# Two tiles of a chunked delta-rule recurrence in each step, with parked activations and moved conditioning loads

## What was changed

Two tiles go through each step together (`pair(i)`, four of them, written out, no loop on any engine). Each step of a level handles the four heads of the two tiles: twice the matmuls, and copies and additions of twice the columns in as many instructions as one tile had. In the chunk loop d, u, state and outputs of both tiles stand side by side. The conditioning product is cut into quarters of a slab (`late_piece`, four matmul groups of 256 columns); `fill` puts eight quarters between the levels and sixteen into the chunk loop. Each pair takes three groups (six slabs); four groups (eight slabs) are done before, in the LoRA and key-norm loops of the kk stage. The wide product of the short sequences with their states (L1333), which DVE masked and reduced (L1871, L1875), becomes 32 small matmuls over masked columns (arm). v is turned by plain matmuls straight from z, without the padded copy on ACT.

The room for the doubled buffers is xT's: x is stored to device memory (x_park) in the w_in stage, and loaded back after the recurrence, ahead of w_uk. The order of some preparation moves: POOL and DVE do elementwise of the next pair within the chunk loop, ACT does it ahead of the first copy of d and after the third.

```diff
@@ SP
+            sp.wait_ge(h_prompt, KT)
+            sp.wait_ge(h_sample, KT)
+            sp.dma_start(x_park, x_home[:, :]).then_inc(x_parked, 16)
...
+            load_late(0)
+            load_late(1)
             sp.wait_ge(last_out, 7)
...
+            load_late(2)
+            load_late(3)
             sp.wait_ge(lora_mm, 2 * RT)
+            states_in(0)
+            for L in range(4, 2 * GAP_GROUPS + 2):
+                load_late(L)
+            for i in range(PAIRS):
+                if i + 1 < PAIRS:
+                    sp.wait_ge(pe_pair, i * PE_N + PE_S0)
+                    states_in(i + 1)
+                for n in range(2 * PAIR_GROUPS):
+                    L = 2 * (GAP_GROUPS + PAIR_GROUPS * i) + 2 + n
+                    if L < N_LATE:
+                        load_late(L)
+                if i + 1 < PAIRS:
+                    states_out(i)
...
+            states_out(PAIRS - 1)
+            sp.wait_ge(state_out, 16 * 17 * PAIRS)
+            sp.wait_ge(pe_pair, PAIRS * PE_N)
+            sp.dma_start(x_home[:, :], x_park).then_inc(x_back, 16)
@@ PE, before the recurrence
+            def late_piece(L, x, b):
+                s, c, ks = LATE_SLOTS[L % 2], slice(256 * (x % 2), 256 * (x % 2) + 256), range(4 * (x // 2), 4 * (x // 2) + 4)
+                if x == 0:
+                    pe.wait_ge(slab_in[s], late_ready(L))
...
+                if j == 1:
+                    late_turn(0, bank[7])
+                    late_slab(2, bank[7])
+                if j == 4:
+                    late_slab(3, bank[7])
...
             for j in range(RT):
                 wait(pe, kk_sq, j + 1)
-                if j >= 2:
-                    wait(pe, kk_nrm, j - 1)
-                pe.matmul(bank[6 + j % 2][:, 0:NTOK], blk, sq[:, j % 2, :], start=True, stop=True).then_inc(kk_mm, 1)
+                if j:
+                    wait(pe, kk_nrm, j)
+                pe.matmul(bank[6][:, 0:NTOK], blk, sq[:, j % 2, :], start=True, stop=True).then_inc(kk_mm, 1)
+                if j in (0, 4):
+                    late_turn(1 + j // 4, bank[7])
+                if j % 2 == 0:
+                    late_slab(4 + j // 2, bank[7])
@@ PE, a pair: levels
+                    if n == 2:
+                        act_done(ACT_S0)
+                        for u in range(2):
+                            for s in range(NS):
+                                for h in range(2):
+                                    mm = pe.matmul(bank[h][0:64, 64 * u:64 * u + 64], arm[u][H[h], 64 * s:64 * s + 64],
+                                                   s0t[H[h], u, s // 2, 64 * (s % 2):64 * (s % 2) + 64], start=(u == 0 and s == 0), stop=False)
+                        mm.then_inc(pe_pair, 1)
+                        fill(2, 3)
...
+                for n in range(5):
+                    for h in range(2):
+                        pe.wait_ge(e_nt, i * 10 + 2 * n + h + 1)
+                        pe.wait_ge(e_t, i * 12 + 2 * n + h + 1)
...
+                    between(n)
+                    for h in range(2):
+                        pe.wait_ge(e_y, i * 10 + 2 * n + h + 1)
...
+                    fill(*((0, 1), (1, 2), (3, 4), (5, 6), (7, 8))[n])
@@ PE, a pair: chunk loop
+                for c in range(NCH):
...
+                    if c == 0:
+                        turn(0)
+                    else:
+                        fill(*((12, 14), (16, 18), (22, 24))[c - 1])
+                    pe.wait_ge(e_d, i * NCH + c + 1)
...
+                    if c + 1 < NCH:
+                        delta_keys(c + 1).then_inc(p_x, 1)
+                    if c < 3:
+                        fill(*((8, 10), (14, 16), (18, 20))[c])
+                    pe.wait_ge(e_u, i * NCH + c + 1)
...
+                    if c == 0:
+                        bonus(0)
+                        fill(10, 12)
...
+                    if c == 2:
+                        dve_done(DVE_SN0)
+                        turn_states(0, bank[5])
+                        dve_done(DVE_BON1)
+                        sample_states(1, bank[7])
+                        fill(20, 22)
@@ ACT, a pair
+                late_copy(group, bank[6])
+                if i + 1 < PAIRS:
+                    elementwise(2 * i + 2)
+                for c in range(NCH):
@@ DVE, a pair: chunk loop
+                    if c == 1:
+                        if i + 1 < PAIRS:
+                            elementwise(2 * i + 2)
+                            scan(2 * i + 3)
+                        sample_states(0, bank[5])
+                        bonus(1)
+                if i + 1 < PAIRS:
+                    elementwise(2 * i + 3)
```

More of the change, by code:

```diff
@@ L966, in _ @@
                 if j == 0:
-                    elementwise(0, 0)
-            tile(0, 0)
-            tile(1, 1)
-            with act.Fori(1, RT // 2 - 1) as i:
-                for u in range(2):
-                    tile(i * 2 + u, u)
-            tile(RT - 2, 0)
-            tile(RT - 1, 1, False)
+                    elementwise(0)
+                if j in (3, 7):
+                    late_copy(2 + j // 4, bank[7])
+            elementwise(1)
+            for i in range(PAIRS):
+                pair(i)
             def gn_squares(j):
@@ L1356, in tile @@
[L1356 to L1369 removed]
+                        dve_done(DVE_NTS)
@@ new lines, in pair, with delta_keys @@
+                        mm.then_inc(p_inc, 1)
+                    fill(*((0, 1), (1, 2), (3, 4), (5, 6), (7, 8))[n])
+                def delta_keys(c):
+                    r = slice(CH * (c % 2), CH * (c % 2) + CH)
+                    for u in range(2):
+                        for h in range(2):
+                            mm = pe.matmul(bank[h][r, 64 * u:64 * u + 64], ar[64:128, 2 * u + h, c, 0:CH], uv[64:128, u, c, H[h]], start=(u == 0), stop=(c == 0 and u == 1))
+                    return mm
@@ new lines, in bonus, with sample_states, turn_states @@
+                def bonus(u):
+                    pe.wait_ge(ew_rk, 2 * i + u + 1)
+                    pe.matmul(bank[7][:, 0:NTOK], blk, rkk[:, u, :], start=True, stop=True).then_inc(pe_pair, 1)
+                def sample_states(u, b):
+                    pe.wait_ge(e_uve, 2 * i + u + 1)
+                    for h in range(2):
+                        mm = pe.matmul(b[H[h], :], bks[0:64, u, H[h]], uve[0:64, h, :], start=True, stop=True)
+                    mm.then_inc(pe_pair, 1)
+                def turn_states(u, b):
+                    for q in range(4):
+                        tr = pe.transpose(b[:, q * P:(q + 1) * P], s0t[:, u, q, :], ident)
+                    tr.then_inc(pe_pair, 1)
@@ L1387, in tile @@
+                dve_done(DVE_OS)
                 for c in range(NCH):
@@ L1430, in tile @@
-                wait(pe, mod_ready, j * 2 + (N_G0 + 2))
-                wait(pe, e_st, j * NCH + NCH)
-                pe.transpose(bank[5][0:64, 0:P], st[:, (NCH - 1) % 2, :], ident).then_inc(pe_tile, 1)
-            pairs(pe, tile)
-            pe.wait_ge(act_tile, (RT - 1) * ACT_N + ACT_STT)
+                    if c == 0:
+                        mm = delta_keys(0)
+                    else:
+                        pe.wait_ge(p_x, i * (NCH - 1) + c)
+                        pe.wait_ge(e_st, 8 * i + 2 * c)
+                        for u in range(2):
+                            for h in range(2):
+                                mm = pe.matmul(bank[h][r, 64 * u:64 * u + 64], abr_[u][H[h], 0, tok], st[H[h], (c - 1) % 2, u, :], start=False, stop=(u == 1))
@@ new lines, in pair @@
+                    mm.then_inc(p_u, 1)
+                    if c + 1 < NCH:
[3 more added lines that the diff above has]
+                    pe.wait_ge(e_u, i * NCH + c + 1)
+                    for u in range(2):
+                        for h in range(2):
+                            mm = pe.matmul(bank[4][H[h], 256 + 64 * u:320 + 64 * u], bkT[:, u, c, H[h]], uv[:, u, c, H[h]], start=True, stop=True)
@@ L1884, in tile @@
[L1884 to L1892 removed]
+                ch.mark(dve.tensor_tensor(ts_t[0:32], ts_t[0:32], bcast(const[0:32, C_ID:C_ID + 32], 4), ALU.add))
```

907 lines of the change are left out of this document (466 added, 441 removed).

## The computation

```python
m = silu(c) @ w_ada + b_ada            # shift1, scale1, gate1, shift2, scale2, gate2; w_ada is 2048 x 12288
h = x * (1 + scale1) + shift1
P = h @ w_in
# RWKV-7 group: 16 heads x 64, one state S (64 x 64) a head
def step(S, inp):                       # token by token
    r, w, k, v, kk, a = inp
    sa = S @ kk
    S = S * w[None, :] - outer(sa, kk * a) + outer(v, k)
    return S, S @ r
# group norm, bonus term, gate; latent attention for the other 8 heads
x = LN1(alpha * x + gate1 * (concat(rwkv, mla) @ w_out))
h2 = x * (1 + scale2) + shift2
x = LN2(alpha * x + gate2 * (relu(h2 @ w_up)**2 @ w_down))
```

## The kernel as it stood

| | us |
|---|---|
| three runs | 2194.74, 2203.14, 2203.25 |
| median | 2203.14 |
| the profiled execution | 2208.08 |
| its span, first to last instruction | 2206.4 |
| recurrence, first key product to last state turned | 405.9 to 853.8 |

### Its profile

One profiled execution on the slowest core, in us unless ns is written; L12 is line 12 of the kernel. 1 busy time (PEld: TensorE's weight loads), 2 busy tenths in 40 slices (PEclk: granted clock), 3 DMA queues, 4 the chain that ended last, 5 costly groups with the idle time before them and its releaser, 6 DMA issues.

```text
span 2206.4 us, 38945 instructions
## 1 busy us (share of the span) xinstructions
PE 1887.7 (86%) x14792; PEld 1610.9 (73%) x14792; DVE 1201.9 (54%) x1759; ACT 309.5 (14%) x819; POOL 361.6 (16%) x543
## 2 busy tenths in 40 slices
PE   4789998588878788986467978999999999999995
PEld 2279996355545454565345977999999999999995
DVE  1067763734333332632135678766676666667676
ACT  0030003222212211312122004000000000000002
POOL 0001002222222110343400125100110011001113
PEclk8789999678787777957788987999999999999997
DMA  9965542144444446040414442455545554555431
GB/s 332 347 219 172 171 119 84 44 164 164 164 150 156 148 159 215 19 137 6 148 44 153 153 153 77 154 167 174 157 154 164 175 159 153 164 165 170 153 115 43
DMA packets 284819, 328.89 MB, mean 149 GB/s; under 512 B 30931, under 2 KB 230132, under 8 KB 284212
## 3 DMA queue, kind: packets, MB, share of 16 engines
q1 hardware_dynamic: 275522, 314.83, 43.9%
q10 hardware_dynamic: 5548, 8.01, 1.1%
q0 software_dynamic: 3584, 3.68, 0.6%
HBM read 321.27 MB, written 5.21 MB: 148 GB/s over the span
## 4 chain that ended last, share of the span: by engine, by line
PE 76%; DVE 8%; issue 5%; DMA 4%; ACT 2%; SPq 2%; POOL 1%; DVEq 0%; ACTq 0%; POOLq 0%
PE bank L1188 17%; PE bank L1189 17%; PE bank L1190 17%; PE bank L1147 4%; DMA slab<-in_w_ada_dram 3%; PE bank L1551 1%; PE bank L1368 1%; PE bank L1529 1%; PE bank L1159 1%; DVE xT L2089 1%; PE bank L1465 1%; PE bank L1569 1%; PE bank L1469 1%; PE bank L1609 1%; PE bank L1554 1%
## 5 line engine op out<-in xcount | busy, mean ns | idle before, releaser
L1188 PE MATMUL bank<-arena_hi 128*128 128x288 f32 (+1 forms) x2864 | 856.9, 299 | 41.4 <-DVE hT_lo L1717 27.7
L1190 PE MATMUL bank<-arena_hi,slab_lo 128*128 128x288 f32 (+1 forms) x2864 | 846.8, 296 | 0.0
L1188 PEld LDWEIGHTS bank<-arena_hi 128*128 128x128 f32 (+1 forms) x2864 | 539.7, 188 | 49.7 <-DVE hT_lo L1717 25.0
L1189 PE MATMUL bank<-hT_lo,arena_hi 128*128 128x288 f32 (+2 forms) x1840 | 549.1, 298 | 0.0
L1190 PEld LDWEIGHTS bank<-arena_hi,slab_lo 128*128 128x128 f32 (+1 forms) x2864 | 543.0, 190 | 0.0
L2029 DVE TENSOR_TENSOR slab_lo<-slab,arena_hi 128x2048 fp32r<-128x2048 f32 x144 | 351.1, 2438 | 5.0
L1189 PEld LDWEIGHTS bank<-hT_lo,arena_hi 128*128 128x128 f32 (+2 forms) x1840 | 349.2, 190 | 0.0
L2028 DVE CAST arena_hi<-slab 128x2048 fp32r<-128x2048 f32 x144 | 176.6, 1227 | 285.2 <-PE bank L1190 263.5
L1189 PE MATMUL bank<-arena_hi 128*128 128x288 f32 x1024 | 302.1, 295 | 0.0
L1189 PEld LDWEIGHTS bank<-arena_hi 128*128 128x128 f32 x1024 | 192.2, 188 | 0.0
L777 POOL TENSOR_TENSOR arena<-arena 128x288 f32<-128x288 f32 x64 | 67.2, 1051 | 653.1 <-ACT arena L1093 653.1
(11 more groups left out here) (352 smaller groups left out, 2155.5 us busy)
## 6 DMA issues: line engine op xcount, KB each, us to landing
slab<-in_w_ada_dram SPq DMA_DIRECT2D x48, 2048.0 KB, 9.1
slab<-in_w_up_dram SPq DMA_DIRECT2D x32, 2048.0 KB, 9.3
slab<-in_w_down_dram SPq DMA_DIRECT2D x32, 2048.0 KB, 8.1
slab<-in_w_in_dram SPq DMA_DIRECT2D x16, 2048.0 KB, 8.5
slab<-in_w_out_dram SPq DMA_DIRECT2D x8, 2048.0 KB, 8.9
slab<-in_cache_latent_dram SPq DMA_DIRECT2D x96, 128.0 KB, 2.4
slab<-in_cache_latent_dram ACTq DMA_DIRECT2D x32, 128.0 KB, 3.5
arena<-in_cache_krope_dram POOLq DMA_DIRECT2D x112, 32.0 KB, 2.3
```

Source lines behind the costliest of these rows:

```text
L1188: pe.matmul(b[0:w, 0:NTOK], w_hi[:, k, 0:w], x_hi[:, k, :], start=(k == 0), stop=False)
L1189: pe.matmul(b[0:w, 0:NTOK], w_hi[:, k, 0:w], x_lo[:, k, :], start=False, stop=False)
L1190: mm = pe.matmul(b[0:w, 0:NTOK], w_lo[:, k, 0:w], x_hi[:, k, :], start=False, stop=(k == KT - 1))
```

## On the chip

The edit saved 4.7% of the run time.

The changed kernel took 2098.76 us (median of four runs, 2095.19 to 2101.59) beside 2198.94 for the kernel before on the same chip: ratio 0.9534, 95% interval 0.950 to 0.9567. Six later runs of it on another chip gave 2095.50, ratio 0.9492 (0.9453 to 0.9531). Forecast were 2118 us and 2070 to 2178. The sign and the mechanism held. The time was 19 us shorter than forecast, and two errors of opposite sign are in that: 27 us too much for the recurrence and 9 too little for the kk stage.

What follows compares the result with a forecast made beforehand. The recurrence's 448 us were put down to PE's work, its lowered clock and 85 us of standing; -448 + 30 + 324 + 9 = -85, and 2208 - 85 - 5 = 2118 us, range 2070 to 2178.

Steps and rivals of the forecast that it cites:

- The recurrence: All four pairs: 81 us each, 324 in place of 448, from 62 us work, 8.5 us waits and the clock.
- thirty ends in a wait: PE's work in a pair: half as many matmul groups end in a wait, counted busy; 4 us less.
- The kk stage: Before the recurrence: late slab 4 and added preparation start the recurrence at 436 in place of 405.9; +30, bounds +4 and +50.
- DVE is the bound from there: kk stage from the second norm's product at 404: DVE's remaining work plus the second tile's preparation (4) ends at 437.
- The end: Behind the recurrence: later state transfers and x ahead of w_uk delay w_uk; +9 us, bounds +3 and +13.
- the 3 for the later states: At the end: the second tile's states are turned last, so their eight transfers start 3 us later against PE.
- A clock that stays up: Pairs: PE is dense enough to keep the clock up; a pair 70.5 us, 2076 us in all; chance 0.17.
- The rival of slabs setting the chunk loop: Chunk loop: four slabs through two slots behind 16 state transfers, 10 us more a pair; 2158 us; chance 0.18.
- Stalls of written-out code: Pairs: written-out code waits for its instructions at two places a pair, 58 us; 2176 us; chance 0.07.
- The slower case: Pairs: clock stays at 1.2 GHz through most; 2240 us at mean clock 0.60, 2323 at 0.50; chance 0.07.
- One of the signs of being wrong: Levels of the recurrence: the prediction is wrong if PE stands there for DVE.
- 15 us for the loop: Recurrence of the kernel before: PE's two loop jumps cost 7.3 us each; written-out code was priced at 0.

Runs made afterwards that it cites:

- The run with the early addition: Changed kernel with VectorE's addition of group 2 moved from behind the fifth key norm to behind the third; 2090.07 us, ratio 0.9485.
- x last: Changed kernel with the load of x from device memory issued behind w_uk and w_uv; 2089.27 us, ratio 0.9445.
- w_uk early: Changed kernel with x loaded behind w_uk and w_uv, and w_uk issued between the last pair's two groups of state transfers; 2090.74 us, ratio 0.9435.

## Looking back

### Why the prediction was nearly right

**The recurrence, -124 forecast, -151 measured.** Its steps held. PE's work is 61.3 us a pair (62 forecast). The copy of u is waited for 0.5 us a pair, the jumps are gone, straight code doesn't stall. That the work came out at 61.3 is in part luck: its 4 us for thirty ends in a wait don't follow from the rows given, where one end is 0.44 - 4 x 0.03 = 0.32 us, 9.6 for thirty; what is measured is 71.2 - 5.1 - 61.3 = 4.8, and no run shows how much of it is ends. Two sizes were off. The clock was put at 0.90 and 0.80 and was 0.90 to 0.92 in the levels, and 0.77, 0.85, 0.81 and 0.96 in the chunk loops; over a pair 0.88 in place of 0.85, some 3 us each. The waits were 8.5 forecast and 4.5 measured: a slab was to be 3 us late in each pair and was so in two of the four, by 1.70 and 0.91; level 0 waits 2.64 in place of 1.5, key masks of level 1 nothing in place of 0.5, the copy of d 0.25 in place of 0.9. Levels came out at 38.2 us (41), chunk loops at 32 to 38 (40). Four times 6.8 us are the 27 by which the gain was put too small.

**The kk stage, +30 forecast, +38.6 measured** (95.4 us from w_in's end to the first pair product, at 442.76, in place of 56.8; w_in ended 1.7 us earlier, so against the forecast 436 it is 6.8 us late). SP's order was read rightly: slab 4 was at 401.85 (401.6), the second norm's product at 405.4 (404), VectorE the bound from there. The failed step is "DVE is the bound from there [...] 404 + 1 + 31 - 3 + 4": it took VectorE's queue to be fed throughout. PE's queue has slab 6 ahead of the next key-norm product, slab 6 waits for VectorE's addition of group 2, and that stands behind five norms. So VectorE stood 3.76 us for PE, and the last turn came late too. (Two readings of rows 9 were off as well: VectorE had a gap of 2.20 us at 382 and was not busy throughout from 377, and the row puts PE's 5.08 us down to ScalarE.) The run with the early addition prices this at 4.1 of the 8.6 us. The forecast never followed the wait that the change itself added to what is queued behind it; the rest is the second norm's product at 405.4 in place of 404, and the 3.4 us from VectorE's last norm, done at 439.3, to the first pair product: in them lie the last turn, its addition and the pair's first preparation, which the sum left out.

**The end, +9 forecast, +8.8 measured** (20.5 - 11.7), and its two parts too: 6 for x, shown by x last; the 3 for the later states can be a part of the 7 us that w_uk early took away, but no run has them alone.

**The rivals.** A clock that stays up came nearest in pair 3 alone: 0.94, and 70.3 us against the 70.5 named, which agree by chance, as the rival had full clock and 8.5 us of waits and the pair has 65.8 us busy and 4.5 of waits, with no next pair to prepare. The Trainium skill's rule ("TensorE: Matmul & The Clock Gate", Part 1), that idle gaps gate the clock and sustained work releases it, agrees with the direction from before to after (0.78 and 85 us idle, 0.88 and 17.9); by itself it would not give the stretch of pair 0 in the last section. The rival of slabs setting the chunk loop was false for this kernel and true for the one with fewer quarter products. Stalls of written-out code: no wait by issue of 5 us in any pair, and the straight kernel before is faster than the loop. The slower case needed a mean clock of 0.66; the least of a pair is 0.83. One of the signs of being wrong is half there: PE does stand in the levels for VectorE, 2.64 us a pair where 1.5 was in the sum, but for the masks of level 0 and never for the addition.

**What is not explained.** The prediction set 15 us for the loop. Straightened alone, the kernel before gains 30 to 34. So nearly a quarter of the 151 us could be had without pairing, and the rest of the change took the recurrence from 413 to 296.7 us, 20 us of which is work moved to the kk stage. Why straight code gives more than its jumps isn't known.

### What to carry to other kernels

When a change puts work into an in-order queue, follow each wait that it adds to what stands behind it on that engine, and on to who feeds from there: in the kk stage one small addition behind five norms held a slab, and the slab held the product that the norms needed. A sum of PE's work says little about what its removal brings: 37 us of filling products taken out gave 4 us or less in the pairs, 15 having come back as waits and the rest as a lower clock. Before you widen steps to save waits, write the loop out once by itself: here that was 30 us for two lines. And price a wait by what its removal leaves late: 13.86 us of PE's idle time were worth 4, and 1.15 us a pair taken from the wait for one mask came back as 0.77 for the next.

### What the runs showed of the hardware

The clock was at 1.2 GHz while PE was busy without a gap. Two stretches of 4 us near the end of the changed kernel's pair 0:

```profile
500.00:504.00 4.00, 4.00 (x29) 1.74 (x28) 3.04 (x3) 1.48 (x5) 3.66 (x4) 0.50 0.88 327
...
516.00:520.00 4.00, 4.00 (x31) 2.87 (x33) 0.41 (x3) 1.52 (x4) 0.00 (x0) 0.50 1.07 378
```

From 484 to 513 us PE had one wait, of 0.34 us, and one of 0.51 ahead of the second stretch. The same program had pair 0 at 0.83 and pair 3 at 0.94 in this trace; among all kernels with the same pairs and their slabs transferred a pair took 69.3 to 76.9 us with the same work, the last one always the shortest. In the attention stage of the changed kernel the clock first falls some 60 us after w_uk's product in one trace and 95 in its repeat, and that stretch takes 132.8 and 122.9 us. This is as much as most single edits here are worth; stretches with an anchor in the trace (77.5 to 79.7 us in seven traces) tell edits of 4 us and more apart where whole times don't.
